# Item 0 of each expert stage takes its rows from products with a one-hot matrix, and table 1 and gather 1 come first

### Which function is being tuned?

```python
g_w, g_idx = lax.top_k(softmax(x @ w_group + b_group), 1)          # one group of four experts
e_w, e_idx = lax.top_k(softmax(e_logits of that group), 2)         # two experts in it
gates = sum(one_hot(expert) * e_w / sum(e_w) * g_w)
a = jnp.einsum('nd,edf->nef', x, w_gate)
b = jnp.einsum('nd,edf->nef', x, w_up)
hid = jax.nn.silu(a) * b * gates[:, :, None]
y = jnp.einsum('nef,efd->nd', hid, w_down)                         # h = h + y
```

### Which lines change?

Item 0's rows are no longer gathered. A float one-hot matrix of 64 columns (`hot_first`) is multiplied with the scaled rows that stand in SBUF (`tokbuf`), and the product is the transposed tile that `rows_up(0)` made. `hot_first` lies where item 0's result is written later. Table 1 and gather 1 are the first; table 0, the first gates and table 2 follow item 0's gate and up products. Two groups of idle products and the raw transposes are gone; ScalarE copies the raw rows of layer 1 from the banks of the scaled rows. The own item's down weights, which land in `tokbuf`, wait for the new products.

```diff
+        hot_first = z_flat[:, 2048:2048 + NT * SLOT].rearrange("p (c n) -> p c n", c=NT)
...
         def gathered(q):
-            return f"in{q % 2}", 16 * (q // 2 + 1)
+            return f"in{q % 2}", 16 * ((q + 1) // 2)
+        def turn_of(q):
+            return 1 - q if isinstance(q, int) and q < 2 else q
...
@@ SyncE, expert_own(l)
                 expert_in(l, BUFS - 1, w_in, s_in)
+                sp.wait_ge(E[l]["xt"], 1)
                 expert_down(l, BUFS - 1, w_down, s_down)
...
@@ GpSimd, experts(l)
                 pool.wait_ge(S["h_out"], 16 * NT * (l + 1))
-                for q in range(2):
-                    pool.wait_ge(E[l]["idx"], 2 * q + 2)
-                    gather(q, q, q)
+                pool.wait_ge(E[l]["idx"], 2)
+                gather(1, 1, 1)
...
@@ ScalarE
-            def rows(src_sem, base, dst, done):
-                for i in range(2 * NT):
-                    _, n = tok[i // 2]
-                    act.wait_ge(S[src_sem], base + i + 1)
-                    act.copy(dst[i // 2][0:n, (i % 2) * HALF:(i % 2 + 1) * HALF], PS[0:n, i % 4, :]).then_inc(S[done], 1)
+            def raw_rows():
+                for row, half, bank in ROW_ORDER:
+                    n = tok[row][1]
+                    act.copy(x_rows[row][0:n, half * HALF:(half + 1) * HALF], PS[0:n, bank, :]).then_inc(S["xrows_sb"], 1)
...
@@ VectorE
+            def first_hot(l):
+                chain.link(dve.scalar_tensor_tensor(out=slot_first[:, :], in0=gates[:, :, 0], scalar=1.0, in1=chosen_any[:, :, 0],
+                                                    op0=ALU.add, op1=ALU.mult))
+                for c, (_, m) in enumerate(tok):
+                    last = dve.tensor_scalar(hot_first[0:m, c, :], lanes[0:m, 0:SLOT], slot_first[0:m, c:c + 1], -1.0,
+                                             ALU.subtract, ALU.is_equal)
+                last.then_inc(S["dispatch"], 1)
...
@@ VectorE, experts(l)
-                for q in range(2):
-                    one_hot(l, q)
-                    indices(l, q, q)
+                one_hot(l, 1)
+                first_hot(l)
+                indices(l, 1, 1)
                 weigh(l)
+                x_tile(0, 0)
+                one_hot(l, 0)
+                indices(l, 0, 0)
                 first_gates(l)
                 one_hot(l, 2)
                 indices(l, 2, 2)
                 one_hot(l, 3)
-                x_tile(0, 0)
...
@@ TensorE
-            def rows(src, s, taken, base):
-                for i in range(2 * NT):
-                    at, n = tok[i // 2]
-                    if i >= 4:
-                        pe.wait_ge(S[taken], base + i - 3)
-                    for j in range(4):
-                        mm = pe.transpose(PS[0:n, i % 4, j * P:(j + 1) * P], src[:, (i % 2) * 4 + j, at:at + n], ident)
-                    mm.then_inc(S[s], 1)
...
@@ TensorE, experts(l)
-                for q in range(2):
-                    table_of(q)
-                if l == 1:
-                    pe.wait_ge(S["hrows_sb"], 4 * NT)
-                    rows(xT, "xrows", "xrows_sb", 0)
-                else:
-                    idle_products(4, 5)
-                first_gates()
-                table_of(2)
-                idle_products(3, 5)
+                table_of(1)
+                pe.wait_ge(S["dispatch"], l + 1)
+                pe.wait_ge(S["hrows_sb"], 2 * NT * (l + 1))
                 if l == 1:
                     pe.wait_ge(S["xrows_sb"], 2 * NT)
-                else:
-                    pe.wait_ge(S["hrows_sb"], 2 * NT)
-                rows_up(0, gathered(0)[1], 0)
+                for j in range(4):
+                    for h in range(2):
+                        for c, (_, m) in enumerate(tok):
+                            mm = pe.matmul(PS[:, 0, (2 * j + h) * SLOT:(2 * j + h + 1) * SLOT], tokbuf[0:m, c, bass.ds(h * HALF + j, P, 4)],
+                                           hot_first[0:m, c, :], start=(c == 0), stop=(c == CH))
+                mm.then_inc(el["xt"], 1)
                 for q in range(LAST):
                     gate_up(q, *tiles_in(q), q - 1)
                     if q >= 1:
                         gated_up(q - 1)
+                    else:
+                        table_of(0)
+                        first_gates()
+                        table_of(2)
                     if q + 3 <= LAST + 1:
                         table_of(q + 3)
                     rows_up(q + 1, gathered(q + 1)[1], q)
```

More of the change, by code:

```diff
@@ L182, in hybrid_step @@
         gate_rest = sb("gate_rest", [P, NT, 2])
+        slot_first = sb("slot_first", [P, NT])
         marks = sb("marks", [P, NT, 2, 9], BF16)
@@ L265, in hybrid_step @@
         halves = cst[:, cols["halves"]]
-        names = """h_out ident_in x_row xr_t xr_sb x_in w_v_in const_in small_in gains_in pages_in w_u_in w_out_in
+        names = """dispatch h_out ident_in x_row xr_t xr_sb x_in w_v_in const_in small_in gains_in pages_in w_u_in w_out_in
             fill prep prep_sb xt squared meansq rooted normed
@@ L271, in hybrid_step @@
             logits rinv marked shifted exped picked counted hrows hrows_sb yt added dve_step
-            xrows xrows_sb hrows_t
+            xrows_sb hrows_t
             qkv qkv_sb hsq hms hroot hrec hnormed rot rcos rsin roped kvt kvt_sb rows_out
@@ L836, in _ @@
             route(1)
-            rows("xrows", 0, x_rows, "xrows_sb")
+            raw_rows()
             experts(1)
@@ L954, in indices @@
                 whole = not isinstance(q, int) or q >= 2
-                dve.wait_ge(E[l]["tab"], q + 2 if whole else q + 1)
+                dve.wait_ge(E[l]["tab"], q + 2 if whole else turn_of(q) + 1)
                 w = 3 if whole else 2
                 dve.tensor_reduce(found[:, r, 0:w], PS[:, 7, 0:3 * w].rearrange("p (a b) -> p a b", a=w), AX.X, ALU.add).then_inc(E[l]["idx"], 1)
-                dve.wait_ge(E[l]["idx"], 2 * q + 1)
+                dve.wait_ge(E[l]["idx"], 2 * turn_of(q) + 1)
                 dve.tensor_tensor(where[:, r, :], found[:, r, 0:2], halves, ALU.add).then_inc(E[l]["idx"], 1)
@@ L1361, in table_of @@
                     whole = not isinstance(q, int) or q >= 2
-                    pe.wait_ge(el["hot"], q + 1)
-                    upto(pe, el["idx"], 2 * q)
+                    pe.wait_ge(el["hot"], turn_of(q) + 1)
+                    upto(pe, el["idx"], 2 * turn_of(q))
                     w = 9 if whole else 6
```

### What did one profiled run look like?

The page is one execution under the profiler, slowest core; times in us unless marked ns, Lnnn a source line. Parts: engine busy times, 40 slices in busy tenths (PEclk is TensorE's granted clock), DMA queues, the critical chain, the costliest instruction groups (busy, mean ns, idle before and its releaser), DMA issues. The chain is left out here.

```text
span 716.1 us, 11289 instructions
## 1 busy us (share of the span) xinstructions
PE 625.4 (87%) x4125; PEld 427.5 (60%) x4125; DVE 271.6 (38%) x821; ACT 135.2 (19%) x304; POOL 119.1 (17%) x175
## 2 busy tenths in 40 slices
PE   3999999968999988789999997985996899998860
PEld 1777787855655554567667674674785655555430
DVE  2221231144544422435775776340015363442224
ACT  4112001050111111111111454221015211111100
POOL 0000000002232321004222321230000123222110
PEclk9998999977999999789999998998997899999975
DMA  9886004066899993899423765689906789999525
GB/s 342 271 350 234 2 0 184 1 242 239 336 411 409 410 410 158 281 387 339 124 74 111 241 230 185 229 307 392 413 15 247 284 315 411 412 411 413 203 102 199
DMA packets 60980, 184.83 MB, mean 258 GB/s; under 512 B 12244, under 2 KB 12934, under 8 KB 56702
## 3 DMA queue, kind: packets, MB, share of 16 engines
q1 hardware_dynamic: 49022, 153.16, 56.4%
q0 software_dynamic: 10560, 26.24, 10.3%
q10 hardware_dynamic: 1344, 4.72, 1.7%
HBM read 178.96 MB, written 13.50 MB: 269 GB/s over the span
## 5 line engine op out<-in xcount | busy, mean ns | idle before, releaser
L1293 PE MATMUL PS<-hT,half_b 128*128 128x288 f32 x384 | 105.7, 432 | 7.6 <-DMA half_b<-in_b_w_o 4.3
L1293 PEld LDWEIGHTS PS<-hT,half_b 128*128 128x128 f32 x384 | 75.8, 202 | 31.5 <-issue 9.1
L547 POOL DMA_INDIRECT zT<-h_rows,where x35 | 36.2, 1036 | 256.1 <-DMA h_rows<-tokbuf 214.9
L1293 PE MATMUL PS<-hT,half_a 128*128 128x288 f32 x256 | 68.5, 422 | 0.0
L1399 PE MATMUL PS<-ew_in,zT 128*64 128x256 f32 x480 | 58.9, 401 | 4.7 <-DMA ew_in<-in_moe_w_up 3.0
L552 POOL DMA_INDIRECT y_rows<-zT,where x33 | 33.5, 1015 | 159.0 <-ACT zT L708 154.0
L1293 PEld LDWEIGHTS PS<-hT,half_a 128*128 128x128 f32 x256 | 48.7, 195 | 17.7 <-DVE zT L1141 2.8
L1399 PEld LDWEIGHTS PS<-ew_in,zT 128*64 128x64 f32 x480 | 37.9, 146 | 28.4 <-issue 15.9
L1017 DVE COPY zT<-PS 128x128 f32<-128x128 f32 x33 | 9.6, 292 | 110.6 <-PE PS L1410 104.9
L947 DVE TENSOR_SCALAR zT<-lanes,slots 128x128 bf16<-128x128 bf16 (+1 forms) x222 | 39.0, 248 | 2.5 <-DVE slots L1048 1.6
L708 ACT COPY zT<-PS 128x512 f32<-128x512 f32 x33 | 19.3, 586 | 99.5 <-PE PS L1421 99.5
(11 more groups left out here) (303 smaller groups left out, 896.0 us busy)
## 6 DMA issues: line engine op xcount, KB each, us to landing
ew_in<-in_moe_w_gate SPq DMA_DIRECT2D x15, 1024.0 KB, 16.2
ew_in<-in_moe_w_up SPq DMA_DIRECT2D x15, 1024.0 KB, 17.9
ew_down<-in_moe_w_down SPq DMA_DIRECT2D x15, 1024.0 KB, 15.8
half_b<-in_moe_w_gate SPq DMA_DIRECT2D x6, 1024.0 KB, 12.9
half_b<-in_moe_w_up SPq DMA_DIRECT2D x6, 1024.0 KB, 15.6
half_b<-in_moe_w_down SPq DMA_DIRECT2D x6, 1024.0 KB, 11.8
half_a<-in_moe_w_gate SPq DMA_DIRECT2D x6, 1024.0 KB, 11.2
half_a<-in_moe_w_up SPq DMA_DIRECT2D x6, 1024.0 KB, 12.8
```

Source lines behind the costliest of these rows:

```text
L547: pool.indirect_dma_start(out=x_slots[:, u, :], out_offset=None, in_=h_dram.rearrange("t (h n) -> (t h) n", h=2), in_offset=bass.IndirectO ...
L1293: mm = pe.matmul(PS[:, bank, 0:T], w[:, k, col:col + P], src[:, k, :], start=(k == 0), stop=(k == KT - 1))
```

### How fast was the old version?

| what | value |
| --- | --- |
| time, median of 3 runs | 715.23 us (709.33 to 717.9) |
| the profiled execution's own time | 717.95 us |
| its span | 716.1 us |
| busy: PE, PEld, DVE, ACT, POOL | 625.4, 427.5, 271.6, 135.2, 119.1 us |
| mean granted clock of TensorE | 0.929 of full speed |
| DMA, mean over the span | 258 GB/s |
| one ScalarE copy of a 128x512 bank (L708) | 586 ns |
| gathers and scatters | 35 and 33 |

### Did it help?

Slower: a run takes 3.8% more time than it did.

The changed kernel takes 740.61 us in the median (739.68 to 743.61, 4 runs), the kernel before 712.56 us in the median of the four runs that stand beside it. The ratio is 1.0378, with a 95% interval of 1.0325 to 1.043: the change makes the kernel slower by 28.0 us between these medians, and by 23 to 31 us within the interval. The kernel before scatters by itself: beside the experiments its single runs go from 708.97 to 718.53 us, so differences of 2 or 3 us between medians of four runs say little.

A forecast was written before the change was run, and what follows sets the result against it. The prediction took the DMA engines (share 1.02) to bound the steady part of each layer's expert stage, whose start the change could move. Its sum was 715.2 - 2.3, about 713 us, with a range of 707.5 to 718.5.

The forecast's parts named there:

- The step that failed: Ahead of item 0 in each layer: the change adds 24 products of similar loads, about 4.7 us.
- Item 0 was to start 6.9 us earlier in layer 0 and 4.5 us earlier in layer 1: Start of item 0's products: near 163.4 instead of 170.30 us in layer 0, 558.9 instead of 563.36 in layer 1.
- The terms given for layer 0: Item 0's start in layer 0: one-hot at 156.8, some 0.8 us later, plus 4.7, tile copy 0.8, near 163.4 us.
- item 1's start, not item 0's, sets the end: Expert stage: item 0's down-weight loads and all behind wait on item 1's first products; net 2.3 us earlier, about 0.
- The ping-pong behind item 0: Between item 0's products and item 1's start: tables, gates, one-hots, transposes, copy take about 6.5 us, 4.6 more.
- The strongest way to the other side: Clock stays down: item 0 in layer 1 takes 5.25 not 3.67 us, item 1 1.8 more per layer; about 718; no own chance.
- the likeliest case: Whole kernel: item 1 starts 2.3 us earlier in layer 0, about 0 in layer 1; 713.0 us; within 2%: 0.95.

### Why was the prediction wrong?

The forecast was 713 us, no difference within 2%. Measured were 740.61 us, 28.0 us more than the kernel before, outside the range and on the other side.

The main cause is the form of the new products: an fp32 product with 128 loaded and 64 streamed columns. The step that failed said that they add "24 products of similar loads, about 4.7 us", priced by the 24 raw transposes that took 4.77 us in layer 1. They are 48 instructions and take 14.3 us in each layer, 9.6 us more. Two things were wrong in that price. A transpose of fp32 rows is one instruction, but a true fp32 product is two, each with its own load: the gate and up products stand in the timeline of the kernel before with a count of 32 where the code has 16 calls, which could have been read off. At the 199 ns of one of those transposes (4.77 us / 24) the 48 instructions make 9.5 us. And each of them comes every 298 ns (14.31 us / 48), which makes the rest. The 199 ns were a mean over two widths: the 16 transposes with 128 loaded columns came about 217 ns apart, the 8 with 32 loaded columns about 150 ns.

The loads, and not the 64 columns that stream, go with this rate. Here they are in the kernel after, and below them those of the raw transposes in the kernel before: engine, operation, count, then the shortest, median and longest in ns.

```profile
L1448 PEld LDWEIGHTS PS<-zT,tokbuf x48: 303/326/330, 157.6 to 171.4; 128*128 128x128 f32 x32, 32*128 32x128 f32 x16
L1448 PE MATMUL PS<-zT,tokbuf x48: 436/442/496, 157.6 to 171.4; 128*128 128x64 f32 x32, 32*128 32x64 f32 x16
...
L1352 PEld LDWEIGHTS PS<-cst,xT x24: 97/230/230, 551.8 to 556.2; 128*128 128x128 f32 x16, 128*32 128x32 f32 x8
```

The gate and up products, with 64 columns loaded and 256 streamed, came about 205 ns apart at the same granted clock of 0.50 (20 of them from 580.9 to 584.8 us in the kernel after): four times the stream and half the load, in less time. Why a load of 128 columns lasts 326 ns for a product and 230 ns for a transpose is not shown.

The Trainium skill, in "TensorE: Matmul & The Clock Gate", section "LDWEIGHTS (loading the stationary operand)", says that a load's time goes by its columns and not by its rows. The trace agrees: of these 48 loads the 16 with 32 rows lasted 315 ns in the mean and the 32 with 128 rows 324 ns, while of the transposes' loads the 8 with 32 columns lasted 124 ns in the mean and the 16 with 128 columns 227 ns. Its formula, columns divided by 1.2, gives an estimate of 107 ns for 128 columns; here the loads of 128 columns in fp32 lasted 303 to 330 ns and came every 298 ns, and that measurement decides.

With the one-hot as the loaded operand, the same rows took 12 instructions and 3.6 to 4.3 us, and the kernel 723.44 us instead of 740.61: the form of the products is worth 17.2 us. The other way round, the kernel before with 24 such products added as dead work took 746.41 us, 32.3 us more than without.

Item 0 was to start 6.9 us earlier in layer 0 and 4.5 us earlier in layer 1. (The terms given for layer 0 add up to 163.1 us and not to the 163.4 that was stated.) Counted from the first counting product of each layer, it started 2.55 and 4.52 us later. The difference is 9.5 and 9.0 us, and the mis-sized term, 9.6 us, accounts for it: with the products turned round, item 0 started 6.8 and 4.1 us earlier than before, near what was forecast.

That item 1's start, not item 0's, sets the end, held. With the products turned round item 0 started 6.8 and 4.1 us earlier and the kernel was no faster than before. From the first counting product to the reload of item 0's down weights, from which the weight loads follow each other, the changed kernel loses 24.9 us in the two layers together, and the time lost is 28.0. With the products added as dead work it is 31.7 of 32.3 us, with the tables put between the new products 12.8 of 13.4 us. With the products turned round it is only 4.1 of 9.3 us; what the other 5 us are is not shown, and ten runs of that kernel with two idle products more, in which this stretch is as long, gave 6.0 us.

The ping-pong behind item 0, the chain of tables and one-hots that wait for each other before item 1 can start, was put at 6.5 us, 4.6 us more than before. It took 7.1 us, 5.2 us more, in both layers: right in kind and nearly in size. With table 0, the gates and table 2 put between the new products instead, the gap was 1.9 us and the kernel took 727.55 us, 13.1 us less than with the change as it is. The stretches from counting product to reload fell by 12.1 us together, and the gap alone by 10.5.

The strongest way to the other side was told in kind: the granted clock stays down and item 0's and item 1's products take longer. Item 0 in layer 1 took 6.06 us instead of 3.67, and item 1 took 5.95 and 6.30 us instead of 3.67. It was priced at about 5 us in all, with 718 us as the result; in the steps it is 0.1 + 2.4 + 2.3 + 2.6 = 7.4 us. It was left out of the likeliest case, though nothing in the kernel before spoke for a full clock after 7 us of short waits. With the gap at 1.9 us item 1 ran at a clock of 1.00 even behind 14.5 us of such products at 0.50, so item 1's share comes from the gap. With the long gap and the products turned round, the granted clock was 1.00 from 163.3 to 170.0 us, 0.80 from there to item 1's start at 173.9 and 0.50 behind it until 178.0.

Busy time alone does not tell the clock. In the kernel after, TensorE was busy 13.00 us of the 13 from 158 to 171, with loads for 11.36 of them, and the granted clock was 0.50, the lower of its two levels (1.2 GHz of 2.4), throughout. Where 24 such products were added to the kernel before, the clock was 1.00 from 168.2 to 171.5 us, as they began, and 0.50 from 172 us on, with TensorE busy all the time. Under gate and up products it rose: in the kernel after it was 0.50 from item 1's start at 185.2 to 189.0 us and 1.00 from 191.2 to 194.4.

The Trainium skill says in "TensorE: Matmul & The Clock Gate", section "What's actually happening", that the low clock is the default and that activity releases it. The rise under item 1's products agrees. The fall from 1.00 to 0.50 under the new products, with the engine busy throughout, does not, if busy time is taken for activity, and there the measurement decides.

Putting it together: over what was forecast for the start of item 0 the new products as written cost 9.5 and 9.0 us, the gap costs 5.2 us in each layer, the clock 2.4 us in layer 0 and 5.0 us in layer 1, against 6.9 and 4.5 us to be gained by not waiting for gather 0 and by the raw transposes saved. That is the 24.9 us. Of the 27.6 us between forecast and measurement 18.5 are the products, 7.4 the clock, and 1.3 the gap beyond its 4.6 us. What stays open is how the clock could be held through the gap: two idle products of 0.75 us each left item 1 at 6.0 to 6.4 us, with the time at 740.89 us.

### What carries over to other kernels?

Count instructions, not calls: look up in the trace how many records a product of the same type leaves, and price the load apart from the stream. Take the price from records of one shape, too: the mean of the 24 transposes hid two. Here, with a small one-hot and long rows, it paid to load the one-hot and stream the rows: 12 instructions and 3.6 us against 48 and 14.3 us for the same numbers, and still 5.0 us with the copy and the four transposes that this needs behind it.

Work taken out of the way of one item lands in front of the next. Here the transfers behind hang on the second item, so moving a chain of tables and one-hots behind the first gave back what the earlier start had gained, and item 1's products ran at a lower clock besides.

### What did the runs show of the hardware?

TensorE can be busy without a gap and still be granted 0.50 of its clock for 13 us (13.00 us busy in 13.00, loads 11.36, with the new products). It can also lose the clock while busy: 1.00 from 168.2 to 171.5 us and 0.50 from 172 us on, with such products added to the kernel before.

The rate of such products hardly follows the clock: in that run nine of them began 287 ns apart at a granted clock of 1.00 (574.7 to 577.0 us), and 35 of them 294 ns apart at 0.50 (171.6 to 181.6 us).

Two idle products of 0.75 us in a gap of 7.1 us changed neither the clock nor the time of the products behind (6.00 against 5.95 us in layer 0, 6.43 against 6.30 us in layer 1).
